# The recurrent decay of an RG-LRU stage: exponential and tanh from the gate's tanh by block, with the channel's factor as scale and bias

## What was changed

- VectorE's log_decay goes, all eight. ScalarE's decay now makes an Exp for each block, straight from `thr` (the gate's tanh), with scale and bias both the column of the channel's factor: exp(f t + f) = exp(f (t + 1)). log_tanh makes a Tanh for each block, in place on `thr`, with the halved factor, a new set of eight columns `half[:, 32:40]` that VectorE computes once.
- The Exps come ahead of the Tanhs, since the Tanhs overwrite what the Exps read. decay_done and tanh_done count blocks; the counter loga_ready goes.
- On ScalarE, split_hi(g0 + 5) moves from ahead of log_tanh(1) to behind it. On VectorE, split_lo(g0 + 5) moves from ahead of gate_in(2) to behind scan(3).

```diff
--- before.py
+++ after.py
@@ -277,7 +277,7 @@
         aa = sb("aa", [P, KB, T2], stack=s5)
         gg = sb("gg", [P, KB, T2], stack=s5)
         sb("below", [P, 4480], stack=s5)
-        half = sb("half", [P, 32], stack=s5)
+        half = sb("half", [P, 40], stack=s5)
         rgw = sb("rgw", [P, 2, D], stack=s5)
         s5.close()
         acc = ctx.enter_context(nc.psum_tensor("acc", [P, 4, 512], F32))
@@ -331,8 +331,8 @@
         fin_step, out_done = sem("fin_step"), sem("out_done")
         lru_step, lru_done, rg_in, lru_zero, lam_step = [sem(n) for n in
             ("lru_step", "lru_done", "rg_in", "lru_zero", "lam_step")]
-        tap_done, conv_done, loga_ready, drive_step, scan_done, tanh_done, decay_done, root_done = [sem(n) for n in
-            ("tap_done", "conv_done", "loga_ready", "drive_step", "scan_done", "tanh_done", "decay_done", "root_done")]
+        tap_done, conv_done, drive_step, scan_done, tanh_done, decay_done, root_done = [sem(n) for n in
+            ("tap_done", "conv_done", "drive_step", "scan_done", "tanh_done", "decay_done", "root_done")]
 
         def g(name, b=0):
 
@@ -1490,19 +1490,24 @@
                     act.activation(dst[:, b, :], acc[:, n % 4, 0:T2], ACT.Tanh, scale=0.5,
                                    bias=half[:, 8 * i + b:8 * i + b + 1]).then_inc(evacuated[n % 4], 1)
 
+            def decay(part):
+
+                for b in range(4 * part, 4 * part + 4):
+                    n = RG_OUT[b]
+                    act.wait_ge(evacuated[n % 4], n // 4 + 1)
+                    act.activation(aa[:, b, :], thr[:, b, :], ACT.Exp, scale=half[:, 24 + b:25 + b],
+                                   bias=half[:, 24 + b:25 + b]).then_inc(decay_done, 1)
+
             def log_tanh(part):
-                q = slice(4 * part, 4 * part + 4)
-                act.wait_ge(loga_ready, 4 * part + 4)
-                act.activation(fl(thr[:, q, :]), fl(aa[:, q, :]), ACT.Tanh, scale=0.5).then_inc(tanh_done, 1)
-
-            def decay(part):
-                q = slice(4 * part, 4 * part + 4)
-                act.wait_ge(tanh_done, part + 1)
-                act.activation(fl(aa[:, q, :]), fl(aa[:, q, :]), ACT.Exp).then_inc(decay_done, 1)
+
+                for b in range(4 * part, 4 * part + 4):
+                    act.wait_ge(decay_done, b + 1)
+                    act.activation(thr[:, b, :], thr[:, b, :], ACT.Tanh, scale=half[:, 32 + b:33 + b],
+                                   bias=half[:, 32 + b:33 + b]).then_inc(tanh_done, 1)
 
             def root(part):
                 q = slice(4 * part, 4 * part + 4)
-                act.wait_ge(tanh_done, part + 1)
+                act.wait_ge(tanh_done, 4 * part + 4)
                 act.activation(fl(thr[:, q, :]), fl(thr[:, q, :]), ACT.Sqrt, scale=-0.25).then_inc(root_done, 1)
 
             def out_hi(b):
@@ -1515,11 +1520,11 @@
                 last_tap(m)
                 if m == 0:
                     load_tables(0)
-            act.wait_ge(lam_step, 8)
+            act.wait_ge(lam_step, 9)
             for b in range(4):
                 gate_tanh(b)
+            decay(0)
             log_tanh(0)
-            decay(0)
             split_hi(r0 + 11)
             last_tap(7)
             root(0)
@@ -1527,9 +1532,9 @@
             load_tables(0)
             for b in range(4, KB):
                 gate_tanh(b)
+            decay(1)
+            log_tanh(1)
             split_hi(g0 + 5)
-            log_tanh(1)
-            decay(1)
             root(1)
             split_hi(g0 + 6)
             split_hi(g0 + 7)
@@ -2163,6 +2168,7 @@
             dve.tensor_tensor(soft, negc, soft, ALU.add).then_inc(lam_step, 1)
             dve.wait_ge(lam_step, 5)
             dve.tensor_scalar(negc, soft, -4.0, None, ALU.mult).then_inc(lam_step, 1)
+            dve.tensor_scalar(half[:, 32:40], soft, -2.0, None, ALU.mult).then_inc(lam_step, 1)
             for n in range(2):
                 dve.tensor_scalar(half[:, 8 * n:8 * n + 8], pr[:, PC["brg"] + 8 * n:PC["brg"] + 8 * n + 8], 0.5, None,
                                   ALU.mult).then_inc(lam_step, 1)
@@ -2204,12 +2210,6 @@
                 dve.tensor_tensor(gg[:, b, 0:T1], acc[:, n % 4, 0:T1], rstd[:, META:T2], ALU.mult)\
                     .then_inc(evacuated[n % 4], 1)
 
-            def log_decay(b):
-                n = RG_OUT[b]
-                dve.wait_ge(evacuated[n % 4], n // 4 + 1)
-                dve.tensor_scalar(aa[:, b, :], thr[:, b, :], 1.0, negc[:, b:b + 1], ALU.add, ALU.mult)\
-                    .then_inc(loga_ready, 1)
-
             def driven(part):
 
                 q = slice(4 * part, 4 * part + 4)
@@ -2221,7 +2221,7 @@
             def scaled_drive(part):
 
                 q = slice(4 * part, 4 * part + 4)
-                dve.wait_ge(decay_done, part + 1)
+                dve.wait_ge(decay_done, 4 * part + 4)
                 dve.wait_ge(root_done, part + 1)
                 dve.scalar_tensor_tensor(out=fl(thr[:, q, :]), in0=fl(aa[:, q, :]), scalar=1.0, in1=fl(thr[:, q, :]),
                                          op0=ALU.add, op1=ALU.mult).then_inc(drive_step, 1)
@@ -2256,9 +2256,6 @@
 
             for m in range(7):
                 rec_step(m)
-            dve.wait_ge(lam_step, 8)
-            for b in range(4):
-                log_decay(b)
             driven(0)
             rec_step(7)
             gate_in(0)
@@ -2269,12 +2266,10 @@
             scaled_drive(0)
             scan(0)
             scan(1)
-            for b in range(4, KB):
-                log_decay(b)
-            split_lo(g0 + 5)
             gate_in(2)
             scan(2)
             scan(3)
+            split_lo(g0 + 5)
             driven(1)
             gate_in(3)
             scaled_drive(1)
```

## The program it belongs to

```python
def rglru_mixer(x, w_in, conv_w, conv_b, w_rg, b_rg, w_ig, b_ig, lam, w_out):
    gate_in, rec_in = jnp.split(x @ w_in, 2, axis=-1)
    gate = jax.nn.gelu(gate_in)
    u = conv_b + sum(xp[:, j:j + t_len] * conv_w[j] for j in range(4))     # xp: rec_in, padded
    r = sigmoid(blocks(u) @ w_rg + b_rg)                                    # 8 blocks of 128 channels
    i = sigmoid(blocks(u) @ w_ig + b_ig)
    log_a = (-8 * softplus(-lam)) * r
    a = exp(log_a)
    h = scan(h * a + sqrt(-expm1(2 * log_a)) * (i * u))                     # over tokens
    return (h * gate) @ w_out
```

## Where the time went without the edit

| | |
|---|---|
| median of 3 runs | 1201.13 us |
| the profiled execution | 1200.68 us |
| its span | 1198.9 us |
| TensorE busy | 1177.8 us |
| VectorE busy | 841.9 us |
| ScalarE busy | 675.6 us |
| granted TensorE clock, mean | 0.997 |

### One profiled run, no edit

One profiled execution on the slowest core, in us unless ns is written; L12 is line 12 of the kernel. 1 busy time (PEld: TensorE's weight loads), 2 busy tenths in 40 slices (PEclk: granted clock), 3 DMA queues, 4 the chain that ended last, 5 costly groups with the idle time before them and its releaser, 6 DMA issues.

```text
span 1198.9 us, 25314 instructions
## 1 busy us (share of the span) xinstructions
PE 1177.8 (98%) x9608; PEld 1154.8 (96%) x9608; DVE 841.9 (70%) x1263; ACT 675.6 (56%) x1021; POOL 38.4 (3%) x60
## 2 busy tenths in 40 slices
PE   8999999999999999999999999999999999999996
PEld 8999989999999999999999889999999989999996
DVE  6996767987855877776667648666545898676443
ACT  6655546746634666655556537566444777665441
POOL 2002310100000000000000000000000000000000
PEclk9999999999999999999999999999999999999998
DMA  6565434576553565666644326555665545665661
GB/s 219 165 189 154 134 111 121 175 226 184 169 150 132 159 196 189 184 185 189 181 142 123 106 73 209 175 175 180 191 186 165 156 127 183 200 185 183 187 183 52
DMA packets 56775, 197.52 MB, mean 165 GB/s; under 512 B 7152, under 2 KB 9456, under 8 KB 56576
## 3 DMA queue, kind: packets, MB, share of 16 engines
q1 hardware_dynamic: 53856, 192.96, 53.1%
q10 hardware_dynamic: 2848, 3.56, 0.9%
HBM read 195.45 MB, written 1.05 MB: 164 GB/s over the span
## 4 chain that ended last, share of the span: by engine, by line
PE 85%; DVE 8%; ACT 4%; issue 1%; DMA 1%; POOL 0%; ACTq 0%; DVEq 0%; POOLq 0%; SPq 0%
PE acc L447 25%; PE acc L449 25%; PE acc L448 25%; DVE wlo L1566 3%; PE acc L492 1%; PE acc L493 1%; PE acc L494 1%; ACT whi L1067 1%; DVE softp L2064 1%; PE mix L740 1%; DVE sp L2054 1%; PE mix L721 1%; ACT softh L1377 1%; ACT sp L1369 1%; ACT sp L1371 1%
## 5 line engine op out<-in xcount | busy, mean ns | idle before, releaser
L1067 ACT ACTIVATE whi<-raw 128x1024 fp32r<-128x1024 f32 x366 | 384.9, 1056 | 344.1 <-PE acc L449 309.3
L1566 DVE TENSOR_TENSOR wlo<-raw,whi 128x1024 fp32r<-128x1024 f32 x366 | 447.1, 1224 | 187.2 <-ACT whi L1067 187.0
L447 PE MATMUL acc<-xh,whi 128*128 128x256 f32 (+1 forms) x1728 | 494.0, 286 | 2.3 <-DVE wlo L1566 1.9
L449 PE MATMUL acc<-xh,wlo 128*128 128x256 f32 (+1 forms) x1728 | 490.0, 284 | 0.0
L448 PE MATMUL acc<-xl,whi 128*128 128x256 f32 (+1 forms) x1728 | 489.5, 283 | 0.0
L447 PEld LDWEIGHTS acc<-xh,whi 128*128 128x128 f32 x1728 | 326.1, 189 | 7.0 <-issue 3.1
L449 PEld LDWEIGHTS acc<-xh,wlo 128*128 128x128 f32 x1728 | 326.5, 189 | 0.0
L448 PEld LDWEIGHTS acc<-xl,whi 128*128 128x128 f32 x1728 | 325.0, 188 | 0.3
L448 PE MATMUL acc<-hl,whi 128*128 128x256 f32 (+1 forms) x688 | 195.5, 284 | 0.0
L447 PE MATMUL acc<-hh,whi 128*128 128x256 f32 (+1 forms) x688 | 195.0, 283 | 0.0
L449 PE MATMUL acc<-hh,wlo 128*128 128x256 f32 (+1 forms) x688 | 194.7, 283 | 0.0
(11 more groups left out here) (363 smaller groups left out, 1289.7 us busy)
## 6 DMA issues: line engine op xcount, KB each, us to landing
raw<-w SPq DMA_DIRECT2D x366, 512.0 KB, 3.7
hT<-xT ACTq DMA_DIRECT2D x2, 512.0 KB, 6.2
mem<-memT ACTq DMA_DIRECT2D x1, 1024.0 KB, 5.8
rgw<-w ACTq DMA_DIRECT2D x2, 512.0 KB, 4.8
out<-hT SPq DMA_DIRECT2D x8, 128.0 KB, 2.0
xdt<-wsmall ACTq DMA_DIRECT2D x1, 192.0 KB, 6.7
pr<-par ACTq DMA_DIRECT2D x1, 114.0 KB, 4.4
hT<-metaT ACTq DMA_DIRECT2D x1, 64.0 KB, 5.5
```

What stands on the lines that cost most here:

```text
L447: nc.tensor.matmul(dst, whi[:, slot, n, :], rh, start=first, stop=False)
L449: return nc.tensor.matmul(dst, wlo[:, slot, n, :], rh, start=False, stop=last)
L1067: act.activation(whi[:, j, :, :].rearrange("p k c -> p (k c)"), raw[:, j, :], ACT.Copy)\
L1566: dve.tensor_tensor(wlo[:, j, :, :].rearrange("p k c -> p (k c)"), raw[:, j, :], whi[:, j, :, :].rearrange("p k c -> p (k c)").bitcast(F32 ...
```

## A guess before measuring

In the recurrent stage VectorE's queue bounds the kernel, with ScalarE setting both hand-overs; TensorE has no idle time behind. Part one's 1.28 and part two's 1.0 make +2.3 us, median 1203.4 (+0.19%), range 1201.3 to 1205.0.

## On the chip

The edit hardly moved the run time (+0.2%).

The changed kernel takes 1203.38 us (median of 14 runs, 1202.44 to 1204.12), the one before 1200.82 (14 runs beside them, 1200.27 to 1201.64): ratio 1.002, 95% interval 1.0012 to 1.0029, or 1.4 to 3.5 us slower. The profiled execution is the fastest of the fourteen, 1202.44 us; in it ScalarE's first gate_tanh comes at 946.44, 0.61 us sooner than in the profile of before (947.05). That is not the change's doing. The last instruction ahead of the one small product that the change adds, VectorE's product for `negc`, starts 0.66 us sooner as well.

A forecast was written before the change was run, and what follows sets the result against it.

The forecast's parts named there:

- The price: ScalarE's step for each 272-column activation with two pointers: 0.50 us, between bounds of 0.34 and 0.61.
- Part one, +1.28: Blocks 0 to 3: eight activations delay split_hi(r0 + 11) to 954.14, gate_in(1) slips too, TensorE's wait becomes 1.79; +1.28 us.
- Part two, +1.0: Blocks 4 to 7: VectorE's saved 1.06 us becomes a wait; the late split_hi(g0 + 5) delays scaled_drive(1); +1.0 us.
- rival 1: Pointers cost nothing, step 0.34; part one +0, part two -0.3 us, median 1200.8, not slower; chance 0.10.
- Behind it: After scaled_drive(1): VectorE's queue passes the slip on unchanged; TensorE's new wait of 1.1 us adds no further loss.
- The chances: Whole kernel: faster 0.02, within 0.2% (2.4 us) 0.49, slower 0.49; the sum as it stands 0.70.
- 2 (no overlap): Both parts' activations step by the whole 0.60, +3.9 us, median 1205.0; Tanhs alone +3.1, 1204.2; chance 0.15.
- 3 and 4: 3: real gain over 2.4 us, chance 0.02. 4: TensorE takes the slip up behind 987, +0 to +1, chance 0.03.

The follow-up runs named there:

- e1: Changed kernel with constants in place of the pointer columns for scale and bias of Exp and Tanh; 1200.72 us against 1201.08 for the kernel before, ratio 1.0000.
- e2: Changed kernel with only the scale a column of half, the bias a constant -1.0; 1202.09 us against 1201.08 for the kernel before, ratio 1.0009.
- e3: Changed kernel with blocks 0 to 3 as before, the new order of splits kept; 1202.35 us against 1201.08 for the kernel before, ratio 1.0009.
- e5: Changed kernel with both splits of g0 + 5 back at their old places; 1203.62 us against 1201.25 for the kernel before, ratio 1.0021.
- e7: Kernel before with log_decay(4 to 7) ahead of scan(0) and scan(1) on VectorE; 1200.34 us against 1201.25 for the kernel before, ratio 0.9995.
- e6: Kernel before with only the two splits of g0 + 5 moved as in the change; 1202.25 us against 1201.25 for the kernel before, ratio 1.0009.
- e8: As e7, plus split_hi(g0 + 4) ahead of root(0), behind its table load; 1199.94 us against 1201.25 for the kernel before, ratio 0.9990.

## Afterwards

### Why the prediction held

The forecast was +2.3 us, 1203.4 by the median; measured are 1203.38, +2.56 by medians and +2.37 in the stage. That the median fell on the number is luck: the kernel before was 1200.82 over 14 runs and not 1201.13, and the change cost 2.56 by the medians and not 2.3, so that 0.31 and 0.26 cancel. 0.2 us of the medians' difference stands outside the stage, within the interval. By its steps:

- *The price.* Step 0.50 forecast, 0.507 measured (four in 2.03), 0.603 of duration as last_tap's 0.60. The estimate by the rule of the Trainium skill ("ScalarE: Activation LUTs", What ACT_TABLE_LOAD costs), 506 ns, was the closer one, and e1 and e2 show its 93 ns a pointer as 92 and 91. The sum of 2.4 that it gives is the stage's 2.37.
- *Part one, +1.28.* split_hi(r0 + 11) comes 7.15 us behind the first gate_tanh, against 5.81: +1.34. TensorE's wait is 1.83 (1.79 forecast). The 0.06 is the step: 8 x 0.007. That VectorE's four products cost nothing there is shown by e3.
- *Part two, +1.0.* scaled_drive(1) comes 24.93 us behind the first gate_tanh, against 22.55: +2.38 for both parts (2.27 forecast). The 1.06 us saved on VectorE turned into a wait of 1.60 for TensorE, as written. The wait for the split was 1.00, not the 1.4 that I named: gate_in(2) came 19.57 us behind the first gate_tanh, 0.4 later than worked out (966.2 - 947.05 = 19.15), since I took TensorE's unit to be there as soon as its last load was over; the split_lo itself came at 22.24, where 22.14 was worked out. No term of the sum hung on it, but rival 1 did: with the same 0.3 to 0.4, e1 kept 0.11 of its 0.3.
- *Behind it.* The new wait ahead of gate 6 is 0.88 (1.1 forecast), and costs nothing more; the wait for out_lo is 1.72 against 1.66, and behind 988.65 TensorE's loads show no wait until the closing statistics, near 1191.
- *The chances.* The forecast stood at the bound of 2.4 us, and so does the result: +0.20%, whose interval reaches from 0.12 to 0.29%. Slower than before is shown; on which side of 0.2% is not.
- *The rivals.* 1 (pointers free) fell with the duration of 603 ns; e1 made the case that it describes, at -0.11 us in the stage where -0.3 was worked out. Its step of 0.34 was mis-added: by the rows at 1088 and 256 columns (1.12 and about 0.41 us) 16 more columns are 0.01, so 0.31 becomes 0.32, which is what e1 measures. 0.34 stood as the lower bound of the price, and nothing of the forecast hung on it. 2 (no overlap) fell with the step of 0.507: a Tanh four instructions behind its Exp overlaps like any other. 3 and 4 did not occur.

Right in the sum, but blunt in one place: I put the 1.0 us of part two down to the late split, as the row of VectorE shows it. In the changed kernel that row is right, but the root stands close behind it: it ends at 971.08, 0.29 us ahead of scaled_drive(1). e5 takes the late split away and gets 0.16 us back, since the root then holds scaled_drive(1). What costs is all of ScalarE's work ahead of the root, split and activations together.

### What to carry to other kernels

Before moving work from one engine to another, find the hand-overs: the places where the first engine waits for the second. Work that leaves the first engine ahead of a wait only makes the wait longer; work that comes to the second engine ahead of the hand-over delays it in full, unless the second engine was waiting itself. Here 2.3 us left VectorE, for which TensorE waits, and 3.6 us came to ScalarE, for which VectorE waits, and the kernel lost 2.4.

Before replacing a product by a pointer, add up the steps. Here one wide activation over four blocks steps by 1.15 us, four narrow ones without pointers by 1.28, with one pointer by 1.65 (in e2 the Tanhs start at 952.34 and the split behind them at 953.99), with two by 2.03. So it was the pointers, far more than the cutting up, that cost. And where an engine waits for a helper's result, it may be enough to put that helper ahead of work nobody waits for: e7 does, with 0.80 us less of stage, though its times alone are not clear of noise.

A filler that stands in a wait (the split of g0 + 5) is free only as long as the wait is there. Whoever removes the wait has to pay for the filler.

### What the runs showed that I had not expected

- Scale and bias that read the same column cost as two pointers: 603 ns against 512 with one and 420 with none, over 272 columns.
- The effect of an order depends on the form around it: the same two moves cost 1.11 us of stage in the kernel before (e6) and 0.16 in the changed one (2.37 - 2.21, e5), each read from one profile.
- A split_hi between a table load and the Sqrt that needs it takes 1.06 us (956.06 in e8), against 1.04 to 1.06 at other places, and a table load that is placed by hand ahead of it takes the 1.28 of the others. That window can be used.
